# Three of four idle products of a constant given up in an 18-stage transformer kernel

## The edit

Every call of `hold` issues `n // 4` products in place of `n`. No other line differs. Calls with n from 1 to 3 issue none, 4 to 7 issue one, 8 issues two, 20 five, 22 five, 34 eight. Over the whole program 417 such products become 65.

```diff
     def hold(self, pe, bank, n):
 
-        for _ in range(n):
+        for _ in range(n // 4):
             pe.mm(self.ps[bank][:, 0:P], self.ident, self.ident)
```

## What the kernel has to compute

```python
def rmsnorm(x, g):
    xf = x.astype(jnp.float32)
    y = xf * lax.rsqrt(jnp.mean(xf * xf, -1, keepdims=True) + EPS)
    return (y * g.astype(jnp.float32)).astype(x.dtype)

def macaron_half_ffn(x, pre_g, post_g, w_gate, w_up, w_down):
    h = rmsnorm(x, pre_g)
    h = (jax.nn.silu(h @ w_gate) * (h @ w_up)) @ w_down
    return x + 0.5 * rmsnorm(h, post_g)
...
def reference(x, ...):
    x = first_block(x, ...)
    x = second_block(x, mem_2, ...)
    return third_block(x, meta_tokens_3, ...)
```

## The kernel as it stood

| what | value |
|---|---|
| time, median of 3 runs | 3268.89 us (3265.82 to 3275.85) |
| the profiled execution's own time | 3306.84 us |
| its span in the profile | 3305.0 us |
| mean granted TensorE clock | 0.973 of full speed |
| TensorE busy (matmul) | 3151.1 us, 95% of the span |
| VectorE / ScalarE / GpSimd busy | 54% / 46% / 28% |
| chain of waits, share of TensorE / VectorE / ScalarE | 82% / 9% / 5% |

### Its profile

One profiled execution on the slowest core, in us unless ns is written; L12 is line 12 of the kernel. 1 busy time (PEld: TensorE's weight loads), 2 busy tenths in 40 slices (PEclk: granted clock), 3 DMA queues, 4 the chain that ended last, 5 costly groups with the idle time before them and its releaser, 6 DMA issues.

```text
span 3305.0 us, 64207 instructions
## 1 busy us (share of the span) xinstructions
PE 3151.1 (95%) x27446; PEld 3024.0 (91%) x27446; DVE 1798.4 (54%) x3040; ACT 1518.2 (46%) x2548; POOL 909.2 (28%) x481
## 2 busy tenths in 40 slices
PE   8999999999898999998998999999989999998999
PEld 8997899998688999998886889989979999997898
DVE  5456554647664645447565644454453646547554
ACT  5444444543322544437654544444343444544453
POOL 3321132331333332322220213322212233232232
PEclk9999999999899999999999999999989999998999
DMA  6552355564201555553341435535422454552364
GB/s 236 186 173 84 116 187 171 191 193 160 90 3 41 178 186 171 179 167 132 122 160 62 156 115 191 187 130 178 160 96 90 160 179 147 191 192 71 104 197 135
DMA packets 133388, 484.55 MB, mean 147 GB/s; under 512 B 14959, under 2 KB 17151, under 8 KB 132399
## 3 DMA queue, kind: packets, MB, share of 16 engines
q1 hardware_dynamic: 131120, 470.25, 43.1%
q0 software_dynamic: 1984, 10.19, 1.0%
HBM read 479.34 MB, written 1.05 MB: 145 GB/s over the span
## 4 chain that ended last, share of the span: by engine, by line
PE 82%; DVE 9%; ACT 5%; issue 2%; POOL 1%; DMA 0%; SPq 0%; DVEq 0%; ACTq 0%; POOLq 0%
PE ps L185 81%; DVE lo L162 2%; ACT hi L182 1%; ACT arena L182 1%; DVE tmp L170 1%; PE ps L193 1%; DVE sq L162 1%; DVE arena L170 1%; DVE arena L162 1%; ACT L182 1%; POOL small L162 1%; DVE yT L170 1%; POOL lo L162 0%; DVE xT L162 0%; ACT sq L182 0%
## 5 line engine op out<-in xcount | busy, mean ns | idle before, releaser
L162 POOL TENSOR_TENSOR lo<-raw,hi 128x1024 fp32r<-128x1024 f32 x271 | 691.0, 2550 | 1723.7 <-ACT hi L182 1723.5
L182 ACT ACTIVATE hi<-raw 128x1024 fp32r<-128x1024 f32 x814 | 852.5, 1052 | 422.9 <-PE ps L185 311.7
L185 PE MATMUL ps<-hh,lo 128*128 128x256 f32 x3696 | 1027.9, 281 | 0.0
L185 PE MATMUL ps<-hh,hi 128*128 128x256 f32 x3456 | 970.4, 284 | 24.8 <-ACT arena L182 9.2
L162 DVE TENSOR_TENSOR lo<-raw,hi 128x1024 fp32r<-128x1024 f32 x543 | 702.1, 1296 | 523.2 <-ACT hi L182 503.1
L185 PE MATMUL ps<-hl,hi 128*128 128x256 f32 x3456 | 935.5, 281 | 0.6 <-DVE hl L162 0.6
L185 PEld LDWEIGHTS ps<-hh,lo 128*128 128x128 f32 x3696 | 705.2, 191 | 0.0
L185 PEld LDWEIGHTS ps<-hh,hi 128*128 128x128 f32 x3456 | 661.9, 192 | 33.1 <-ACT arena L182 12.6
L185 PEld LDWEIGHTS ps<-hl,hi 128*128 128x128 f32 x3456 | 641.5, 190 | 1.0 <-DVE hl L162 0.8
L185 PE MATMUL ps<-hfh,lo 128*128 128x256 f32 (+1 forms) x1760 | 493.9, 281 | 0.0
L185 PE MATMUL ps<-hfh,hi 128*128 128x256 f32 (+1 forms) x1520 | 426.5, 281 | 0.0
(11 more groups left out here) (385 smaller groups left out, 4708.7 us busy)
## 6 DMA issues: line engine op xcount, KB each, us to landing
raw<-in_l_ffn_w_gate SPq DMA_DIRECT2D x88, 512.0 KB, 3.4
raw<-in_l_ffn_w_up SPq DMA_DIRECT2D x88, 512.0 KB, 3.4
raw<-in_l_ffn_w_down SPq DMA_DIRECT2D x88, 512.0 KB, 3.4
raw<-in_g SPq DMA_DIRECT2D x88, 512.0 KB, 3.4
raw<-in_u SPq DMA_DIRECT2D x88, 512.0 KB, 3.4
raw<-in_d SPq DMA_DIRECT2D x88, 512.0 KB, 3.4
raw<-in_ffn_w_gate SPq DMA_DIRECT2D x44, 512.0 KB, 3.3
raw<-in_ffn_w_up SPq DMA_DIRECT2D x44, 512.0 KB, 3.4
```

The lines of the kernel that those rows point to most:

```text
L162: return self.e.tensor_tensor(o, a, b, op)
L182: return self.e.activation(o, a, f, **kw)
L185: return self.e.matmul(o, a, b, start=first, stop=final, skip_group_check=loose)
```

## On the chip

The edit cost 1.3% of the run time.

| what | before | after |
|---|---|---|
| time, median | 3272.37 us (3265.82 to 3288.12, 4 runs) | 3321.18 us (3320.0 to 3335.04, 4 runs) |
| ratio to before | | 1.0127, 95% interval 1.0094 to 1.0159 |
| span of the profiled execution | 3305.0 us | 3318.5 us |
| mean granted TensorE clock | 0.973 | 0.947 |
| stretches at 1.2 GHz, added up | 177 us | 353 us |

The kernel became slower by 1.27%, about 41 us.

What follows compares the result with a forecast made beforehand. The prediction took TensorE's matmul issue to bound the kernel. Clock losses of +50 us, less 8 us of delay taken away, gave about +42, with some falls in idle time +38: 3307 us, range 3276 to 3340.

Steps and rivals of the forecast that it cites:

- each fall of the clock: Where waits lose their products TensorE drops to 1.2 GHz for 3.4 us, costing about 1.6 us of dense work.
- the +50 us: All clock losses summed: RMS exits +16, layer exits +12, mixer entries +9, RWKV stage +5, attention and small chained products +8.
- the products behind the last wait of a step: In front of attention transposes, 59 products, 14 us at most, delay something; giving them up was credited 8 us.
- the 84 us of work taken off TensorE: Whole program: 352 products fewer at 0.24 us each, mostly in the shadow of VectorE, GpSimd and ScalarE.
- stage ends: Twelve RMS exits, a few of which were to fall already, were to cost +16 us.
- layer exits: Four layer exits lose 19 of 22 holds and wait longer; two falls each, +12 us.
- mixer entries: Three mixer entries, treated like the layer exits with two falls each, were to cost +9 us.
- the RWKV stage: The RWKV stage was to cost +5 us through the lower clock.
- The transposes' part: Attention: stages and small chained products at half speed, +8 us; delay removed in front of the transposes, 8 us less.

## Review

### Why the prediction was right

**The outcome and its main cause.** The forecast was 3307 us, +38 us on 3269 us, slower with 80%. Measured were 3321.18 us beside 3272.37 us, ratio 1.0127 (about +41 us), and in a second set of runs, on another chip, 1.0095 (+31 us). The cause is TensorE's clock. In the profile it was granted at 0.973 before and 0.947 after, which makes 353 us at 1.2 GHz in place of 177 us. The runs show that it is this and not the products as such: issued as fewer and longer ones with all their columns, they left time (0.9989, 0.9966 to 1.0012) and clock (0.974) where they were; issued in full number with a quarter of the columns, they let the clock fall to 0.936 and cost 2.6%.

**The price of a fall.** The prediction priced each fall of the clock at 1.6 us: 3.4 us at 1.2 GHz, in which a row at 0.50 shows 11 matmuls in two microseconds and one at 1.00 shows 21. In the changed kernel such rows show 11 and 20. With each matmul of the kernel before set beside the same one of the changed kernel, the gaps that went from 2.4 to 1.2 GHz became 63.1 us longer and those that went back 16.2 us shorter: 46.9 us net, against the +50 us at which the prediction put all falls. The Trainium skill, "TensorE: Matmul & The Clock Gate", section "What's actually happening", says that the default state is the throttled one and that activity releases it. This case's traces agree: from 3064 to 3088 us, with 78 matmuls in 24 us, the clock stayed at 0.50, and it was back at 1.00 only once dense matmuls had run again (0.67 from 3088 to 3092 us, then 1.00).

**What the products cost.** The prediction said that only the products behind the last wait of a step, those in front of the attention transposes, delay anything, and credited 8 us. The size was right: gaps at 2.4 GHz in both traces, outside dense runs, became 10.1 us shorter. The place was right in part: about 4 us of it lie in the last attention stage, and they come back with the transposes' products alone given up; over the whole program that run shows no return in such gaps (+0.5 us). Most of the 84 us of work taken off TensorE lay in other engines' shadow: at the first stage's end ScalarE's first square releases TensorE 4.26 us after the sum, with the products as without them.

**Where it is lost.** The terms by place were right in direction; their sizes are not confirmed. The prediction put +42 us on stage ends, layer exits, mixer entries and the RWKV stage. With the products given up everywhere but before the attention transposes, the ratio was 1.0060 (1.0032 to 1.0087), about +20 us, with a clock of 0.954, and from 200 to 220 us the clock was 0.64 in place of 1.00. In the one trace of that run clock changes cost 37.9 us, so whether this term was right or twice too large stays open. The transposes' part was forecast as +8 us for the clock and -8 us for the delay. Alone it gave 1.0013 (0.9982 to 1.0044), so the net of about zero holds; in the last attention stage the two sides can be seen, 1.9 us shorter work and then 7.3 us longer. A later expectation, written after the first two traces, was that this part gains 11 us because the same instructions stood 11 us closer there. That was wrong twice. Only 6 of the 11 us come with this part alone. And the count left out the stretch at 1.2 GHz behind them, which this part alone brings about (0.60 from 3064 to 3088 us; 1.00 with only the other products given up).

**What was a lucky hit.** The forecast counted new falls, one for a stage end and two for a layer exit or mixer entry; +50 us at 1.6 us each is about 31 of them. The traces show hardly any new ones: there are 33 stretches at 1.2 GHz before and 39 after, but their mean length went from 5.4 to 9.0 us. The fall after the first stage is a single stretch of 17.1 us, and two in attention stages last 27.3 us each. They cost less for each microsecond than 1.6 us for 3.4; the first, which lies mostly on sums that follow ScalarE's squares, cost about 3 us. In all, 46.9 us net for 353 - 177 = 176 us more at 1.2 GHz is 0.27 us for each, against 1.6 / 3.4 = 0.47. Longer falls at a lower price made nearly the same sum.

### What to carry to other kernels

Before judging an engine's filler work by the time it takes, look at the granted clock of the stretches around it: here about 10 us of 84 stood in the way, and it held 47 us of clock. If filler is to be made cheaper, reduce the number of instructions and keep the streamed columns, which cost nothing here (0.9989), not the other way round (1.0260). A busy share of TensorE near 100% says nothing good of a stretch whose clock is 0.50; compare the time that the same matmuls take, without the filler ones.

### What the runs showed of the hardware beyond that

**A low clock can last through a long stretch of light work, and no long gap is needed for it.** The end of the last attention stage ran at 1.00 when its small products were there, and in the changed kernel at 0.50 for 27.3 us; 24.0 us of work took 33.3 us. In the seven microseconds before that fall TensorE had been idle for at most 0.85 us at a time. With all products but a quarter of the columns, a stretch of 37.5 us at 1.2 GHz began at 3112.4 us after idle times of at most 0.30 us.

**A stretch full of weight loads did not bring the clock back.** With all products but a quarter of the columns, weight loads were busy 20.00 of 20 us at 0.50; nearly all of the matmuls between them streamed 1 or 32 columns each. The Trainium skill, "Trainium Kernel Development and Optimization", section "Performance Expectations", names the busy share of weight loads as a good measure beside the share of peak; here it was 100% over a stretch at half the clock in which half of the matmuls were idle products, so it has to be read with the granted clock.

**Dense matmuls have two paces at the same clock.** Five feed-forward stretches of the kernel before, and then the same of the changed kernel:

```profile
60.00:180.00 120.00, 120.00 (x1021) 120.00 (x1020) 55.27 (x73) 54.93 (x74) 37.19 (x15) 1.00 0.57 187
600.00:720.00 120.00, 120.00 (x1062) 120.00 (x1061) 63.99 (x87) 59.43 (x83) 39.45 (x16) 1.00 0.61 195
1110.00:1170.00 60.00, 60.00 (x512) 60.00 (x511) 32.74 (x47) 29.64 (x43) 18.48 (x8) 1.00 0.58 188
2010.00:2130.00 120.00, 120.00 (x1021) 120.00 (x1021) 50.32 (x63) 54.12 (x76) 36.44 (x15) 1.00 0.58 188
3150.00:3270.00 120.00, 120.00 (x1062) 120.00 (x1061) 58.64 (x77) 56.97 (x76) 38.45 (x16) 1.00 0.60 194
```

```profile
60.00:180.00 120.00, 120.00 (x1021) 120.00 (x1020) 55.38 (x72) 55.02 (x73) 38.26 (x15) 1.00 0.58 186
600.00:720.00 120.00, 120.00 (x1061) 120.00 (x1061) 62.91 (x85) 58.25 (x82) 39.91 (x16) 1.00 0.59 194
1110.00:1170.00 60.00, 60.00 (x531) 60.00 (x531) 35.48 (x51) 32.70 (x48) 21.22 (x8) 1.00 0.61 195
2010.00:2130.00 120.00, 120.00 (x1061) 120.00 (x1060) 51.54 (x64) 56.17 (x77) 37.38 (x16) 1.00 0.59 195
3150.00:3270.00 120.00, 120.00 (x1021) 120.00 (x1021) 60.01 (x81) 55.63 (x78) 39.27 (x15) 1.00 0.57 188
```

In 120 us there are either 1021 or 1061 matmuls, 0.1175 or 0.1131 us each, with the clock at 1.00 in both. Each of these stretches keeps one pace throughout, and the changed kernel, profiled a second time, had the slow one from 600 to 720 us (1021) and the fast one from 3150 to 3270 us (1062). So it isn't fixed by the program. It is 4% of a stage and makes the -20.2 us of the table, and probably much of the spread between runs (3278.82 to 3316.44 us over 25 runs of the kernel before on the second chip). All six other traces, that with fewer and longer products too, are 15 to 27 us shorter in dense gaps than the one trace of the kernel before. So it is that trace that stands out with its slow stretches, as its time does (3306.84 us), and that is the main reason why the two spans differ by only 13.5 us (without the dense gaps it would be about 34 us). What chooses the pace was not tried and stays open; whether giving up the products changes how often the slow one comes cannot be told from one or two traces of each.
